# Six constant fp32 products on TensorE around the router's rank products

**Trace summary.** The page is one execution under the profiler, slowest core; times in us unless marked ns, Lnnn a source line. Parts: engine busy times, 40 slices in busy tenths (PEclk is TensorE's granted clock), DMA queues, the critical chain, the costliest instruction groups (busy, mean ns, idle before and its releaser), DMA issues.

```text
span 1258.3 us, 19187 instructions
## 1 busy us (share of the span) xinstructions
PE 1054.1 (84%) x6081; PEld 466.2 (37%) x6082; DVE 347.6 (28%) x768; ACT 201.2 (16%) x347; POOL 87.6 (7%) x109
## 2 busy tenths in 40 slices
PE   5999999997999999999887878788777666666677
PEld 2988877753333332323232322222222111112122
DVE  2145531335232323322222222222222222222223
ACT  2034643102010111111000000000000001101012
POOL 3002836110000000000000000000000000000000
PEclk8999999998999999999888989888999887888889
DMA  9992857639899999999999999999999999999997
GB/s 366 280 367 67 298 209 235 251 96 417 327 416 418 378 418 373 417 373 417 418 417 419 417 418 417 418 418 417 417 418 416 418 416 417 417 417 416 418 417 285
DMA packets 108089, 464.12 MB, mean 369 GB/s; under 512 B 15697, under 2 KB 35285, under 8 KB 72225
## 3 DMA queue, kind: packets, MB, share of 16 engines
q1 hardware_dynamic: 107432, 462.49, 92.5%
q0 software_dynamic: 576, 1.26, 0.4%
q10 hardware_dynamic: 56, 0.03, 0.0%
HBM read 462.71 MB, written 1.05 MB: 369 GB/s over the span
## 4 chain that ended last, share of the span: by engine, by line
PE 49%; DMA 27%; SPq 18%; issue 3%; DVE 2%; ACT 0%; DVEq 0%
DMA stage<-in_exp_w_dram 25%; SPq L555 16%; PE SC L1289 11%; PE PJ L782 9%; PE PJ L1365 6%; PE PJ L1259 5%; PE PJ L788 2%; PE SC L1298 2%; PE PT L1304 2%; PE PJ L1063 2%; DMA stage<-in_ada_w_dram 1%; PE OB L1304 1%; PE PJ L1269 1%; PE PJ L1096 1%; PE OB L1086 1%
## 5 line engine op out<-in xcount | busy, mean ns | idle before, releaser
L1289 PE MATMUL SC<-stage 128*32 128x512 f32 (+1 forms) x1936 | 309.0, 637 | 172.9 <-DMA stage<-in_exp_w_dram 148.7
L1289 PEld LDWEIGHTS SC<-stage 128*32 128x32 f32 (+1 forms) x1936 | 93.1, 122 | 370.2 <-issue 201.1
L1365 PE MATMUL PJ<-stage 128*32 128x512 f32 (+1 forms) x1120 | 169.0, 595 | 0.1
L2059 DVE TENSOR_SCALAR stage<-SC 128x512 f32<-128x512 f32 x35 | 24.2, 692 | 443.3 <-PE SC L1289 443.3
L1625 ACT ACTIVATE stage<-stage 128x512 f32<-128x512 f32 x35 | 22.0, 630 | 679.1 <-DVE stage L2059 679.1
L782 PE MATMUL PJ<-nT,stage 128*128 128x256 f32 x512 | 116.7, 388 | 0.5 <-DVE nT L1728 0.5
L782 PEld LDWEIGHTS PJ<-nT,stage 128*128 128x128 f32 x512 | 98.3, 194 | 15.4 <-issue 1.4
L1259 PE MATMUL PJ<-ntok,stage 128*64 128x512 f32 x288 | 93.6, 779 | 1.2 <-DVE stage L1957 1.2
L1365 PEld LDWEIGHTS PJ<-stage 128*32 128x32 f32 (+1 forms) x1120 | 48.0, 119 | 119.5 <-issue 118.5
L731 POOL TENSOR_TENSOR stage<-stage 128x512 f32<-128x512 f32 x56 | 70.3, 1287 | 125.7 <-ACT stage L1468 125.2
L2011 DVE TENSOR_SCALAR stage<-stage 128x64 f32 x70 | 14.6, 252 | 158.9 <-issue 158.9
(11 more groups left out here) (377 smaller groups left out, 840.7 us busy)
## 6 DMA issues: line engine op xcount, KB each, us to landing
stage<-in_exp_w_dram SPq DMA_DIRECT2D x352, 1024.0 KB, 19.8
stage<-in_ada_w_dram SPq DMA_DIRECT2D x24, 1024.0 KB, 9.9
stage<-in_w_in_dram SPq DMA_DIRECT2D x19, 1024.0 KB, 10.6
nT<-in_exp_w_dram SPq DMA_DIRECT2D x16, 1024.0 KB, 18.1
early<-in_exp_w_dram SPq DMA_DIRECT2D x16, 1024.0 KB, 19.0
stage<-in_w_out_dram SPq DMA_DIRECT2D x4, 1024.0 KB, 6.1
stage<-in_w_in_dram SPq DMA_DIRECT2D x8, 256.0 KB, 4.9
stage<-in_w_up_nsa_dram SPq DMA_DIRECT2D x2, 1024.0 KB, 10.4
```

Source lines behind the costliest of these rows:

```text
L1289: last = mm(out_, lhs[:, 0:n], quarter(rows, q), tile_position=(0, col), skip_group_check=True, **flags)
L1365: last = mm(XB[r0:r0 + n, :], lhs, weights(ch, (k % 2) * D + half * HD, (k % 2) * D + (half + 1) * HD), start=first, stop=final, tile_posi ...
```

**Old kernel.**

| what | value |
|---|---|
| median of 3 runs | 1263.11 us (1262.37 to 1264.25) |
| the profiled execution: its time | 1260.07 us |
| the profiled execution: its span | 1258.3 us |
| TensorE busy | 1054.1 us (84%) |
| VectorE, ScalarE busy | 347.6 us (28%), 201.2 us (16%) |
| memory traffic over the span | 464.12 MB, mean 369 GB/s |
| mean granted TensorE clock | 0.926 |

**Reference program.**

```python
def moe_ffn(x, w_router, b_router, w1, b1, w2, b2):
    logits = (xt @ w_router + b_router).astype(jnp.float32)
    top_v, top_i = lax.top_k(logits, TOP_K)
    gate = jax.nn.softmax(top_v, axis=-1)
...
    counts = jnp.bincount(e_flat, length=N_EXPERTS)
...
    def expert_block(args):
        xb, e = args
        hcat = xb @ w1[e] + b1[e]
        glu = jnp.minimum(hcat[:, :D_EXPERT], SWIGLU_LIMIT)
        lin = jnp.clip(hcat[:, D_EXPERT:], -SWIGLU_LIMIT, SWIGLU_LIMIT)
        act = glu * jax.nn.sigmoid(SWIGLU_ALPHA * glu) * (lin + 1.0)
        return act @ w2[e] + b2[e]
```

**Modification.** TensorE runs four products of the fp32 identity matrix with 512 columns of `rg1` into the first bank of `SC` before it waits for the membership, and two more after the rank products. `rg1` holds a finished vector by then, and the bank's earlier content has been read, for which the two added waits stand. The bank is written anew by the bias products before it is read again. Nothing reads what the six products write.

```diff
+            def fill(n):
+
+                for _ in range(n):
+                    mm(SC[0][:, :], ident[:, :], rg1[:, 0:HD], start=True, stop=True, skip_group_check=True)
+
             def router():
 
+                pe.wait_ge(n_scaled[0], 2)
+                pe.wait_ge(n_scaled[1], 2)
+                fill(4)
                 pe.wait_ge(memb_done, 1)
                 mm(PT[0][:, 0:NE], lower[:, :], memb[:, 0, :], start=True, stop=True, skip_group_check=True)
...
                 last.then_inc(rank_psum, 1)
+                fill(2)
```

**Predicted.** The prediction took the weight stream to set the pace from the first experts' starved stretch to the end, so only the later start of the first expert's products counted: 1263.1 + 0.8 = 1263.9 us, range 1261.0 to 1266.8.

**Effect.** Change in run time: +0.39%.

The changed kernel took 1269.07 us, median of 4 runs (1261.62 to 1270.38), beside 1262.86 us for the kernel before (1262.37 to 1264.25, 4 runs): ratio 1.0039, 95% interval 1.0021 to 1.0057. Measured again in 12 runs beside 29 of before, it took 1264.80 us (1262.13 to 1271.63) against 1263.24 (1259.31 to 1267.36): ratio 1.0012, interval 0.9998 to 1.0026. Both measurements put it above the kernel before, the second by less and with an interval that just includes no difference. Of all 16 runs of it the mean is 1266.0 us and the median 1265.1; of all 62 runs of the kernel before they are 1263.0 and 1263.1. So the cost is about 2 us by medians and 3 by means, and five of the 16 runs lie above 1269 us, where none of the 62 does.

A forecast was written before the change was run, and what follows sets the result against it.

The forecast's parts named there:

- The fills last 3.44 us at the high clock, and the rank products start 1.35 us late: Router: four fills from 291.9 to 295.35 us, membership ready at 293.98, so rank products start about 1.35 us late.
- the forecast's way to a slower end: Router: fills run at twice their length, rank products wait till 297.3, experts start 4 us late: 1267 us.
- The gather is faster and what it gives back isn't used, because the table comes last: Gather takes 2 us instead of 3.9, ending near 299.5; the table comes last, near 301.8 us.
- The first products start 0.8 us late, since 0.54 us between the turned gather and the bias would stay in the sum: Bias products: table at 301.8 plus 0.54 gives 302.35 us in place of 301.5, 0.8 us late.
- The first experts' products run as before, only later: After the router: nothing absorbs the 0.8 us late start, because the starved stretch grows by as much.
- The low stretch at 323 to 327 us may move, worth 1 to 2 us either way: First experts: the half-clock stretch at 323 to 327 us might also move, worth 1 to 2 us either way.
- The range: Whole kernel: 1261.0 to 1266.8 us; faster by over 0.2% 0.15, within 0.2% 0.65, slower by over 0.2% 0.20.

The follow-up runs named there:

- the covered kernel: Changed kernel plus two unread 512-column fp32 products after the turned gather and two after the first bias products: 1262.92 us beside 1262.84, ratio 0.9998.
- The kernel with the delay alone: Kernel before, with the membership's last reduction run three times on VectorE in place of once, no product added: 1262.00 us beside 1262.84, ratio 1.0001.

**Why the prediction missed.**

The forecast was 1263.9 us, 0.8 us over before, with a range up to 1266.8 us. The kernel took 1269.07 us in the first four runs, 6.2 us over before.

**The main cause.** The fills moved the low clock onto products that the end waits for, and the forecast had no term for that. Without them it lay over the gather, at 0.50 from about 293.4 to 300 us. In the profile of the changed kernel it is at 1.00 there and falls at 306 us, and the first expert's 64 hidden records take 16.69 us in place of 14.00. The gather's saved time is the likely trigger: it took 2.2 us in place of 4.0, but the next step waits for VectorE's table, so the saved time became idle time of TensorE ahead of the bias products, 1.68 us in place of 0.54, followed by 1.77 us of idle time behind them, and the clock fell. With further products, whose results nothing reads, put into both stretches, the clock stayed at 1.00, the 64 records took 13.93 us and the kernel 1262.92 us beside 1262.84 for the one before. That the clock is what slows them is shown in all five traces that have fills and leave the gaps; that the idle time is what brings it down is supported by the covered kernel and by the order of the events, in one trace of each kernel. It isn't the length of one stretch alone: the kernel before idled 1.78 us behind the bias products too, and its clock stayed up. In the five traces that have fills and leave the gaps, the clock always fell within that last stretch; the covered kernel is the only one with fills where TensorE had work in it.

What it costs in time is less firm. The profiled executions are 10.3 us apart; 1.35 us of that lie in the router and 2.73 us with the first experts. But with two fills ahead in place of four the first 64 records took 15.60 us, their stage 65.90 us as against 62.69, and the kernel 1262.39 us beside 1262.84: slow first products without a late start left no loss that can be read, and neither did a late start without slow products (1262.0 us). Why the kernels that have both are slower isn't shown. In times alone the changed and the covered kernel aren't told apart: the intervals of the changed one measured again (0.9998 to 1.0026) and of the covered one (0.9984 to 1.0012) overlap.

**How much of it is chance.** The first measurement's 6.2 us is more than the change costs. The same kernel measured again in 12 runs was 1.6 us above before by the medians, and over all runs of both measurements 2 us by medians, 3 by means. The traces don't fix the size: 1.35 us in the router stage, and 65.1 us for the first experts' stage as the mean of five traces with fills and open gaps, against 63.3 as the mean of the three others, make about 3.2 us together. The stage behind it adds 2.81 us in the changed kernel's first profile, through the low clock near 402 us. That may not be chance: this stage took 66.26 to 68.02 us in the three traces with four fills ahead and open gaps, and 63.83 to 64.40 in the five others; what lengthened the wait ahead of it wasn't tested. The profiles of the first comparison also differ by 1.6 us ahead of the changed instructions and by 1.8 us in the stage from 499 to 565 us. The kernel with the delay alone has 65.34 us in the latter stage too, against 63.65 in the profile of before, so that one needs no fill.

Step by step:

- **The fills last 3.44 us at the high clock, and the rank products start 1.35 us late.** They took 3.63 us in the chain and delayed the rank products by 1.44 us; the table came 1.35 us late. Right, where the clock holds. In the second profile of the same kernel it didn't: the fills took 6.33 us and the router stage was 4.7 us longer than before. That is the forecast's way to a slower end (fills at the low clock, rank products waiting for them), and it does occur in some executions; its 1267 us left out that the clock then falls once more on the first expert's products.
- **The gather is faster and what it gives back isn't used, because the table comes last.** Right, and the reading stopped one step short: time that isn't used is idle time of TensorE, and the forecast didn't ask what its clock does in it.
- **The first products start 0.8 us late, since 0.54 us between the turned gather and the bias would stay in the sum.** Wrong term. In the kernel before the bias products started 1.05 us after the table's last cast (300.47 to 301.52), in the changed one 1.06 us after it. The table set that start already, so the whole 1.35 us went through. The delay alone was taken for the whole cost, though; run by itself, without a product, it left the kernel at 1262.0 us beside 1262.8, with an interval of about 1.8 us to either side.
- **The first experts' products run as before, only later.** This is the step that failed. No term stood for their clock, which was 1.00 at 304 to 318 us before. In the changed kernel it was 0.50 at 306 to 312 us, and 64 records took 16.69 us in place of 14.00.
- **The low stretch at 323 to 327 us may move, worth 1 to 2 us either way.** In the changed kernel's first profile one came later, at 330 to 333 us; in its second none came there, and the stage was 1.15 us shorter for it (64.27 against 65.42 us).
- **The range.** Three runs within 1.9 us were taken for the scatter. In 62 runs the kernel before lies between 1259.2 and 1267.4 us, and its profile, at 1260.07 us, was one of the shorter executions (only seven of the 62 were shorter).

The Trainium skill, "TensorE: Matmul & The Clock Gate", section "What's actually happening", says that the array's clock is throttled by default and released by activity, and that the chip judges activity on a free-running grid that doesn't start anew with the kernel. The traces agree as far as they go: the same kernel had its clock fall at 290 us in one execution and hold until 306 us in another.

**What to carry to other kernels.**

Work that keeps TensorE's clock up is worth its place only if the clock then holds until the products that the end waits for. Here the four products ahead of the rank products alone cost 1.7 us by the medians; filling every idle stretch up to the first expert only won the loss back, and two products ahead, which fit into the wait, with two behind left the time as it was. None of these kernels was faster than the one without fills. Before a stage is made faster, look at what its successor waits for; if that is another engine, the gain turns into idle time right in front of it, and here idle time came back as a low clock on the next products. And where the clock depends on idle stretches, four runs aren't a measurement: a kernel that spans 6.6 us in 29 runs needs a dozen or more before 0.2% can be read (12 runs beside 29 gave intervals of about 0.14% to either side).

**What the runs showed of the hardware.**

- Products of 512 columns placed behind the first bias products cost next to nothing: with them the first expert's products started 4.0 us after the table (299.5 to 303.5), without them 3.9 (303.4 to 307.3). What the profile calls issue there, 1.77 us, runs beside the array's work.
- A low clock lengthened what ran in it: four fills took 6.40 us at 0.50 in place of 3.70 at 1.00, and half of the gather 1.97 us in place of 1.08.
- The clock fell where no single idle stretch was longer than one that the kernel before passed at 1.00. In the changed kernel TensorE idled 1.68 us, ran the bias products for 1.09 us, idled again, and the clock fell 0.4 us into that; in the kernel before it idled 0.54 us, ran them for 1.09 us and idled 1.78 us, and the clock stayed at 1.00.
